# Seven load slots for weight units, filled one by one between modulation chunks, in a hybrid attention and MLP block

### What is the reference?

```python
mod = silu(c) @ w_ada + b_ada                 # 6 vectors: shift, scale, gate, twice
h = rms_norm(x, norm_mix) * (1 + sc_a) + sh_a
p = h @ w_in                                  # 2048 -> 3912 columns
q  = rms_norm(p_cq, q_norm)  @ w_uq           # 512 -> 8 x 192
kv = rms_norm(p_ckv, kv_norm) @ w_ukv         # 256 -> 8 x 256
...                                           # MLA, stick-breaking and forgetting attention, 8 heads each
x = x + g_a * (head_rms_norm(o) @ w_out)      # 2048 x 2048
h = rms_norm(x, norm_ffn) * (1 + sc_m) + sh_m
x = x + g_m * (relu(h @ w_ff1) ** 2 @ w_ff2)  # 2048 -> 8192 -> 2048
return rms_norm(x, final_norm)
```

### Which lines change?

`raw` gets seven slots (`LOADS`), unit u in slot u % 7; `w_hi` and `w_lo` keep four. The 12 KB of a partition that this takes come from a region that the compiler otherwise reserves for descriptors of DMAs: `dynamic_dma_scratch_size=1024`. `load_unit(u)` now waits for `lo(u-7)`. Ahead of the loops SP's list has chunks 0 to 6, then units 0 to 7 with chunks 7 to 11 between them one by one. In the blocks of `w_in` a chunk and a unit follow each other in turn, and chunks go up to one more than before (`stop + WIDE - 1`, `stop + ADA - 1`). In the blocks of `w_in` a unit stands in SP's list 8 units ahead of the block at which it is listed, where it was 4; in the later stages the lead is 8 or 9, where it was 8, with seven slots to hold them. One `hi`, that of unit `B_OUT + 11`, moves behind `out_hi(6)` and `out_hi(7)` in ACT's list. The remaining edits write the same thing in another way: `hi` takes the unit's number, and the loops of SP count u on.

```diff
@@
 RING = 4
+LOADS = 7
 LAG = RING
-AHEAD = LAG + RING
@@
-        raw = sb("raw", [P, RING, UK, BW])
+        raw = sb("raw", [P, LOADS, UK, BW])
+        w_lo = sb("w_lo", [P, RING, UK, BW], F32R)
         w_hi = sb("w_hi", [P, RING, UK, BW], F32R)
-        w_lo = sb("w_lo", [P, RING, UK, BW], F32R)
...
             def load_unit(u):
-                slot = u % RING
-                if u >= RING:
-                    sp.wait_ge(*lo_ready(u - RING))
+                slot = u % LOADS
+                if u >= LOADS:
+                    sp.wait_ge(*lo_ready(u - LOADS))
...
-            for a in range(1, 6):
+            for a in range(1, 7):
                 load_ada(a)
-            load_unit(0)
-            load_ada(6)
-            load_ada(7)
-            for u in range(1, RING):
+            u, ahead = 0, 7
+            for _ in range(LOADS + 1):
                 load_unit(u)
-            u, ahead = RING, 8
+                u += 1
+                if ahead < WIDE + 5:
+                    load_ada(ahead)
+                    ahead += 1
...
                     stop = ada_in_part(p, b).stop
-                    while ahead < (stop + WIDE - 2 if stop + WIDE - 2 <= A_WIDE else stop + ADA - 2):
+                    room = stop + (WIDE if stop + WIDE <= A_WIDE else ADA) - 1
+                    for _ in range(n):
+                        if ahead < room:
+                            load_ada(ahead)
+                            ahead += 1
+                        load_unit(u)
+                        u += 1
+                    while ahead < room:
                         load_ada(ahead)
                         ahead += 1
-                    for _ in range(n):
-                        load_unit(u)
-                        u += 1
...
-                for v in LAT_OF[t - 1] if 1 <= t < H else (-4, -3, -2, -1) if t == 0 else ():
-                    load_unit(B_LAT + AHEAD + v)
+                for _ in LAT_OF[t] if t < len(LAT_OF) else ():
+                    load_unit(u)
+                    u += 1
+            load_unit(u)
+            u += 1
             for j in range(U_OUT):
-                load_unit(B_OUT + AHEAD + j)
+                load_unit(u)
+                u += 1
...
-            def hi(u0, step, it, j):
-                slot = (u0 + j) % RING
-                sc.wait_ge(raw_full[slot], 16 * ((u0 + j) // RING + 1) + (16 * step // RING) * it)
-                if u0 + j >= RING:
-                    sc.wait_ge(unit_used, u0 + j - RING + 1 + step * it)
-                sc.activation(w_hi[:, slot, :, :], raw[:, slot, :, :], ACT.Copy).then_inc(hi_done, 1)
+            def hi(u):
+                sc.wait_ge(raw_full[u % LOADS], 16 * (u // LOADS + 1))
+                if u >= RING:
+                    sc.wait_ge(unit_used, u - RING + 1)
+                sc.activation(w_hi[:, u % RING, :, :], raw[:, u % LOADS, :, :], ACT.Copy).then_inc(hi_done, 1)
...
             out_hi(5)
-            hi(B_OUT + LAG, 0, 0, 7)
             out_hi(6)
             out_hi(7)
-            for j in range(8, U_OUT):
-                hi(B_OUT + LAG, 0, 0, j)
+            for j in range(7, U_OUT):
+                hi(B_OUT + LAG + j)
...
-    nc = bacc.Bacc("TRN2", target_bir_lowering=False, num_devices=1)
+    nc = bacc.Bacc("TRN2", target_bir_lowering=False, num_devices=1, dynamic_dma_scratch_size=1024)
```

More of the change, by code:

```diff
@@ L241, in hybrid_block @@
         ld_x = [sem(f"ld_x{i}") for i in range(4)]
-        raw_full = [sem(f"raw_full{i}") for i in range(RING)]
+        raw_full = [sem(f"raw_full{i}") for i in range(LOADS)]
         ada_full = [sem(f"ada_full{i}") for i in range(WIDE)]
@@ L417, in _ @@
                     ahead += 1
-            for j in range(UNITS - B_FF - AHEAD):
-                load_unit(B_FF + AHEAD + j)
+            for j in range(UNITS - u):
+                load_unit(u + j)
                 if j % 2 == 1 and A_GM + j // 2 + ADA < A_END:
@@ L491, in _ @@
                 sc.activation(squares[b][:, :, :], xT[:, 4 * b:4 * b + 4, :], ACT.Square).then_inc(sq_done, 1)
-            hi(0, 0, 0, 0)
+            hi(0)
             rough(1)
@@ L495, in _ @@
             for u in range(1, RING):
-                hi(0, 0, 0, u)
+                hi(u)
             u = RING
@@ L620, in _ @@
                     for v in LAT_OF[t - 1]:
-                        hi(B_LAT + LAG, 0, 0, v)
+                        hi(B_LAT + LAG + v)
                 if 1 <= t <= H:
@@ L643, in _ @@
                 if t == H + 17:
-                    hi(B_OUT + LAG, 0, 0, 0)
+                    hi(B_OUT + LAG + 0)
             out_hi(2)
-            hi(B_OUT + LAG, 0, 0, 1)
+            hi(B_OUT + LAG + 1)
             out_hi(3)
-            hi(B_OUT + LAG, 0, 0, 2)
+            hi(B_OUT + LAG + 2)
             square_outputs(3)
-            hi(B_OUT + LAG, 0, 0, 3)
+            hi(B_OUT + LAG + 3)
             head_rough(2, AT_ML, H)
@@ L678, in _ @@
                         for j in range(8):
-                            hi(base + LAG, 16, it, 8 * b + j)
+                            hi(base + LAG + 16 * it + 8 * b + j)
                         sc.wait_ge(unit_used, base + 8 * b + 8 + 16 * it)
@@ L690, in down @@
                             if not (last and b == 1 and j >= 16 - LAG):
-                                hi(base + U_FF1 + LAG, 32, it, 16 * b + j)
+                                hi(base + U_FF1 + LAG + 32 * it + 16 * b + j)
                         if last and b == 1:
@@ L714, in lo @@
                 gp.wait_ge(hi_done, u + 1)
-                gp.tensor_tensor(w_lo[:, slot, :, :], raw[:, slot, :, :],
-                                 w_hi[:, slot, :, :].bitcast(F32), ALU.subtract).then_inc(lo_pool, 1)
+                gp.tensor_tensor(w_lo[:, slot, :, :], raw[:, u % LOADS, :, :], w_hi[:, slot, :, :].bitcast(F32),
+                                 ALU.subtract).then_inc(lo_pool, 1)
             gp.memset(pT[:, 0, :], 1.0).then_inc(warm_ready, 1)
@@ L790, in lo @@
                 ve.wait_ge(hi_done, u + 1)
-                ve.tensor_tensor(w_lo[:, slot, :, :], raw[:, slot, :, :],
-                                 w_hi[:, slot, :, :].bitcast(F32), ALU.subtract).then_inc(lo_vec, 1)
+                ve.tensor_tensor(w_lo[:, slot, :, :], raw[:, u % LOADS, :, :], w_hi[:, slot, :, :].bitcast(F32),
+                                 ALU.subtract).then_inc(lo_vec, 1)
             def ada_tile(a):
@@ L1214, in unit @@
             def unit(u, banks, rhs, kt0, ready, first, last):
-                slot = u % RING
+                slot, low = u % RING, w_lo[:, u % RING, :, :]
                 acc = quarters(banks)
@@ L1229, in unit @@
                     for n in range(4):
-                        ins = pe.matmul(acc[:, n, :], w_lo[:, slot, k, n * P:(n + 1) * P], rhs[:, kt0 + k, 0, :],
+                        ins = pe.matmul(acc[:, n, :], low[:, k, n * P:(n + 1) * P], rhs[:, kt0 + k, 0, :],
                                         start=False, stop=last and k == UK - 1, skip_group_check=True)
@@ L1246, in turned_unit @@
                     for t in range(2):
-                        ins = pe.matmul(acc[:, t, :], lhs[:, kt0 + k, 0, t * P:(t + 1) * P], w_lo[:, slot, k, :],
+                        ins = pe.matmul(acc[:, t, :], lhs[:, kt0 + k, 0, t * P:(t + 1) * P], low[:, k, :],
                                         start=False, stop=last and k == UK - 1, skip_group_check=True)
```

### What did one profiled run look like?

One profiled execution on the slowest core, in us unless ns is written; L12 is line 12 of the kernel. 1 busy time (PEld: TensorE's weight loads), 2 busy tenths in 40 slices (PEclk: granted clock), 3 DMA queues, 4 the chain that ended last, 5 costly groups with the idle time before them and its releaser, 6 DMA issues.

```text
span 1243.7 us, 21662 instructions
## 1 busy us (share of the span) xinstructions
PE 1135.1 (91%) x9084; PEld 1091.2 (88%) x9084; DVE 749.7 (60%) x963; ACT 519.1 (42%) x627; POOL 292.4 (24%) x143
## 2 busy tenths in 40 slices
PE   6868788668989899699999999999999999999996
PEld 5858687667857899599999999999999999999995
DVE  5668373845678665688777744544555555455454
ACT  3523324234634534354444533333354544444341
POOL 3845658544630559400000000000000000000000
PEclk8979899989989989999999999999999999999998
DMA  9977676837986369858878665566656666565651
GB/s 370 363 291 313 256 290 242 326 126 276 360 299 203 119 235 390 339 190 282 302 270 313 204 216 191 195 194 192 198 180 207 191 195 194 191 199 171 218 188 68
DMA packets 81311, 296.87 MB, mean 239 GB/s; under 512 B 9024, under 2 KB 9152, under 8 KB 81216
## 3 DMA queue, kind: packets, MB, share of 16 engines
q1 hardware_dynamic: 81216, 295.50, 67.5%
HBM read 293.37 MB, written 2.10 MB: 238 GB/s over the span
## 4 chain that ended last, share of the span: by engine, by line
PE 67%; DMA 11%; POOL 6%; DVE 6%; issue 5%; ACT 4%; SPq 1%; DVEq 0%; ACTq 0%
PE ps L1224 40%; PE ps L1230 20%; DMA raw<-in_weights 9%; POOL w_lo L715 5%; PE ps L1395 2%; DMA ada<-in_ada 2%; ACT w_hi L435 2%; DVE ada L810 1%; PE ps L1242 1%; DVE o_tok L1127 1%; ACT tmp L467 1%; SPq L381 0%; DVE pT L876 0%; PE ps L1247 0%; PE ps L1266 0%
## 5 line engine op out<-in xcount | busy, mean ns | idle before, releaser
L435 ACT ACTIVATE w_hi<-raw 128x1024 fp32r<-128x1024 f32 x362 | 381.2, 1059 | 567.1 <-PE ps L1230 354.9
L791 DVE TENSOR_TENSOR w_lo<-raw,w_hi 128x1024 fp32r<-128x1024 f32 x256 | 315.2, 1240 | 265.3 <-ACT w_hi L435 264.6
L1224 PE MATMUL ps<-hT,w_hi 128*128 128x256 f32 x3072 | 395.5, 283 | 51.5 <-DVEq L878 31.0
L1224 PEld LDWEIGHTS ps<-hT,w_hi 128*128 128x128 f32 x3072 | 376.6, 193 | 56.8 <-DVEq L878 34.0
L715 POOL TENSOR_TENSOR w_lo<-raw,w_hi 128x1024 fp32r<-128x1024 f32 x106 | 253.7, 2411 | 165.7 <-ACT w_hi L435 165.5
L1224 PE MATMUL ps<-act,w_hi 128*128 128x256 f32 x2048 | 252.9, 276 | 0.0
L1224 PEld LDWEIGHTS ps<-act,w_hi 128*128 128x128 f32 x2048 | 241.6, 188 | 0.0
L1230 PE MATMUL ps<-hT,w_lo 128*128 128x256 f32 x1536 | 210.4, 280 | 3.8 <-POOL w_lo L715 3.7
L1230 PEld LDWEIGHTS ps<-hT,w_lo 128*128 128x128 f32 x1536 | 192.5, 191 | 5.6 <-POOL w_lo L715 5.6
L709 POOL TENSOR_TENSOR ssq<-ssq,sq 128x1024 f32<-128x1024 f32 x6 | 14.4, 2405 | 657.3 <-ACT sq L442 657.3
L1230 PE MATMUL ps<-act,w_lo 128*128 128x256 f32 x1024 | 136.9, 276 | 0.0
(11 more groups left out here) (202 smaller groups left out, 828.6 us busy)
## 6 DMA issues: line engine op xcount, KB each, us to landing
raw<-in_weights SPq DMA_DIRECT2D x362, 512.0 KB, 4.4
ada<-in_ada SPq DMA_DIRECT2D x165, 512.0 KB, 6.0
ada_more<-in_ada SPq DMA_DIRECT2D x27, 512.0 KB, 7.3
xT<-in_xt SPq DMA_DIRECT2D x4, 512.0 KB, 7.0
y<-tmp SPq DMA_DIRECT2D x2, 512.0 KB, 2.6
consts<-in_consts SPq DMA_DIRECT2D x1, 580.0 KB, 5.1
y<-sq SPq DMA_DIRECT2D x1, 512.0 KB, 2.6
y<-ssq SPq DMA_DIRECT2D x1, 512.0 KB, 2.6
```

The lines of the kernel that those rows point to most:

```text
L435: sc.activation(w_hi[:, slot, :, :], raw[:, slot, :, :], ACT.Copy).then_inc(hi_done, 1)
L791: ve.tensor_tensor(w_lo[:, slot, :, :], raw[:, slot, :, :], w_hi[:, slot, :, :].bitcast(F32), ALU.subtract).then_inc(lo_vec, 1)
L1224: pe.matmul(acc[:, n, :], w, rhs[:, kt0 + k, half, :], start=first and k == 0 and n % 2 == 0 and half == 0, stop=False, skip_group_check=True)
```

### How long did it take before?

| | us |
|---|---|
| median of 2 runs | 1254.46 |
| the two runs | 1239.45, 1269.47 |
| the profiled execution | 1245.5 |
| its span | 1243.7 |
| PE busy, DVE busy, ACT busy, POOL busy | 1135.1, 749.7, 519.1, 292.4 |
| moved by DMA | 296.87 MB |

### Faster or slower?

The kernel now needs 4.1% less time.

| | before | after |
|---|---|---|
| median, us | 1260.96 (10 runs) | 1194.99 (11 runs) |
| the profiled execution | 1245.5 | 1189.84 |
| its span | 1243.7 | 1188.0 |

The ratio is 0.959, with a 95% interval of 0.953 to 0.965. Single executions of any version can be some 25 us longer than the rest, and so the two medians lie further apart than this ratio says; the ratios, intervals and times given from here on are taken without them.

The account below looks back on a forecast made before the run. PE bounds the MLP; in the five parts of `w_in` late loads keep both PE and DMA waiting. Terms 0 + 6 + 11 + 8 + 7 + 7 + 5.5 = 44.5 us off 1245.5 give 1201, between 1181 and 1238; stated range 1180 to 1235.

Parts of the forecast that it names:

- Start and part 0: First 29 us: first operand delayed by one load, 1.4 us, against units 4 to 7 earlier; taken 0 (-5.5 to 4).
- a DMA that is full here: In the first 29 us, DMA at share 0.97 and 383 GB/s; three more units in stock cost 4.1 us of it.
- Part 3: 59 us of `w_in`: 4.8 of a 5.29 us gap, slow matmuls and small gaps go; taken 8 (4 to 9).
- What would show it: Signs in the profile after: ACT's load waits under 60 us, block 6 gaps shrink, gaps of 2.55 and 8.59 stay.
- Attention: First eight steps, 71 us: 3 of a 3.52 gap, slow matmuls and some five loads fewer; taken 7 (0 to 11).
- The `w_out` terms: `w_out`, 437 to 529 us: three more units already in SBUF, last `hi` no longer late; taken 5.5 (0 to 9).
- puts a unit four units earlier into SP's list, 10.9 us at the pitch, and gives it a slot to land in: SP's list: loads land in 6.0 us (median), so `hi` should find its unit landed and wait for PE instead.
- The circle: In `w_in`: late load makes ACT late, then DVE; chunk slots stay full, SP stops, and the next load is late.
- B: Rival, chunks take over: units are on time, but DVE now waits for chunks; 1223 us, chance 0.17.
- the argument against B: Every stretch from 58 to 287 us has a quarter of DMA unused, so chunks should not become the bound.
- C: Rival: in SP's single list units still wait behind chunks; only three more in stock count, some 4 us; 1241, chance 0.05.
- D: Rival, slower: from chunk 63 on, units in bursts ahead of chunks make each chunk land later; 1272 us, chance 0.05.

Follow-up runs that it names:

- the list alone: New order of SP's list throughout (units 8 ahead, chunk and unit in turn) with four load slots, against the kernel before: ratio 0.991, 1231 to 1241 us.

### Why was the prediction right?

The forecast was 44.5 us under the profiled execution; it became 55.7 by the profiled ones (1245.5 to 1189.8), the right mechanism with too small a sum. Held against its own terms, each stretch taken between the same instructions of PE:

| stretch | taken | measured |
|---|---|---|
| start and part 0 | 0 | 3.7 |
| part 1 | 6 | 8.0 |
| part 2 | 11 | 12.4 |
| part 3 | 8 | 12.1 |
| part 4 | 7 | 9.0 |
| attention up to the score blocks | 7 | 5.2 |
| softmax steps | 0 | 0.3 |
| `w_out` and the norm | 5.5 | 4.2 |
| MLP | 0 | 0.6 |

The terms that were mis-sized are those of the parts, 45 us instead of 32. Attention and `w_out` gave 3 us less than was taken, which hides a part of that in the total. The largest errors:

Start and part 0. The first unit did start 1.2 us later, as said. But the step that calls it "a DMA that is full here" took the share of 0.97 and the 383 GB/s of the earlier trace rows for the ceiling. With more loads in the queue the same stretch has a share of 1.03 and moves 408 GB/s, a load 1.28 us instead of 1.37, and part 0 runs at 24.2 us for eight units, where 21.8 is the pitch. The Trainium skill's limit of about 358 GB/s from HBM for a core (DMA: Bandwidth & Descriptors, Specifications), worked out there as half of a stack's 716 for each of two cores, would have cost the forecast 8 us. With this one core at work it is passed by 50 GB/s over 54 us.

Part 3. Its upper end, 9, was passed. Two things went that I had left standing: the gap of 2.55 at the part's second unit became 1.47, and the slow matmuls behind it went with it (2.11 us instead of 3.67). "What would show it" had said that this gap stays; that sign was wrong. The small gaps ahead of block 6, which I had counted, all closed.

Attention. The gap of 3.52 became 1.63 and the matmuls behind it take 3.40 us instead of 3.78; the gap of 5.57 is still 5.27. So little came of the fewer loads, on which the term of 7 counted for 2.2.

The gap sizes that the prediction gave (3, 1 and 1 us, and 2 for the latent sums, 2.55 and 8.59 to stay) came out as 2.95, 1.17, 1.16, 2.24, 1.47 and 8.58. The `w_out` terms were right in kind.

The step that "puts a unit four units earlier into SP's list, 10.9 us at the pitch, and gives it a slot to land in" counted as one thing what the runs showed to be two of unequal size. The list alone, where it is used in the parts only, brings 43 us with four slots; seven slots alone bring 8. The chain fits this: `lo(u-4)` ends some 3.5 us behind PE's unit u-8 (one `hi` and one `lo`), a load then lands in 6.8 us (the median from 29 to 179 us in the run with the list alone), and `hi(u)` has 10.9 us. ACT's 1.4 us of waits for loads in that run say that this holds unit after unit. The slot comes free in time; only the list must be there already. With seven slots a load even lands later, 9.3 us against the 6.0 of the earlier trace rows, and that does no harm, since it leaves so much earlier. The circle was shown at one more place, by the operand moved ahead of `hi`.

Of the rivals, B did not happen: DVE's waits for chunks were 44.6 us before and are 40.6 after. (The quarter of DMA that the argument against B had unused from 58 on was a fifth up to 96, at the share of 0.79.) C fell with the parts. D is the one that exists. Its mechanism, chunks held behind units in SP's list, is what the new list does with four slots in attention. Its price was 20 to 23 us of clock, which the prediction didn't think of, and some 12 us that the trace puts with late chunks. In both profiles of the full change PE doesn't stand ahead of the third score block. That the change kept clear of the clock's drop was not foreseen, and so is luck: ten idle products elsewhere were enough to bring it on.

### What carries over to other kernels?

In a queue that is issued in order and waits for semaphores, look first at what stands ahead of the late transfer in the list: SP's own waits tell whether it stood for this transfer's slot or for another's. If for another's, more buffers don't help (8 us here). If for its own, they may not be needed either: with the list alone SP stood 81 us for slots and ACT waited 1.4 us for loads. What counts is whether the user of the transfer waits. Move the loads in the list before buying memory, and then look whether the other kind of load now stands behind them. And when a change shows no gain, read the stretches: here two effects of over 20 us cancelled each other in one total.

### What did the runs show of the hardware?

A gap of PE of 1.79 us, ahead of the third score block, was followed by some 50 us at clock 0.50, the lower of its two levels, and the run was 24 us slower; idle products in that gap took both away. In three other profiles gaps of 0.69 to 0.80 us at the same place went with the same drop. Gaps of 2.95 and 8.58 us ahead of the dense matmuls of `w_in` were followed by full clock within two units. The softmax steps have PE busy all the time by the profile (20.00 of 20.00 us) at 0.50 as at 1.00: they don't bring the clock back once it has fallen, and entered at 1.00 they keep it. Here the place of a gap mattered more than its length.

DMA loads of 512 KB went at 408 and 409 GB/s with seven slots, at a share of 1.03, where the same stretch had 383 at a share of 0.97. Rate and share rose by the same 6%: the fullest stretches of this trace read 1.03, and 0.97 still had that much to give.
